# Mixer's middle: logits in head pairs, convolution steps of 512 columns, channel sums added off TensorE

**Trace summary.** How to read it: one execution, slowest core, us unless ns; L and a number is a source line. 1 busy time by engine, 2 the same in 40 slices (tenths; PEclk the granted TensorE clock), 3 DMA queues, 4 the chain that set the end, 5 groups by cost and what they waited for, 6 DMA issues and landing times.

```text
span 644.1 us, 12498 instructions
## 1 busy us (share of the span) xinstructions
PE 570.9 (89%) x4408; PEld 377.4 (59%) x4411; DVE 346.7 (54%) x852; ACT 223.5 (35%) x420; POOL 292.7 (45%) x468
## 2 busy tenths in 40 slices
PE   2899999999999998999999986887698888988981
PEld 2677788877666675877788833443344444444430
DVE  4518999999979897359613386111121122112156
ACT  6445333244755674464334121111011111111222
POOL 5344344459997431344570004544244444454431
PEclk9999999999999999899999789899899999999996
DMA  9132732622222006820849889999999999999963
GB/s 299 36 106 67 224 103 66 141 66 67 66 66 66 1 1 203 320 104 28 325 154 385 287 312 389 376 411 404 409 408 383 407 409 407 407 408 406 400 271 131
DMA packets 66549, 153.24 MB, mean 238 GB/s; under 512 B 14066, under 2 KB 30450, under 8 KB 66510
## 3 DMA queue, kind: packets, MB, share of 16 engines
q1 hardware_dynamic: 61246, 144.09, 60.8%
q0 software_dynamic: 5120, 8.13, 3.4%
q10 hardware_dynamic: 144, 0.52, 0.3%
HBM read 145.11 MB, written 16.27 MB: 251 GB/s over the span
## 4 chain that ended last, share of the span: by engine, by line
PE 65%; DVE 18%; DMA 8%; ACT 4%; issue 3%; POOL 1%; SPq 0%; DVEq 0%; POOLq 0%; ACTq 0%
PE bank L738 28%; PE bank L1058 15%; PE bank L1078 8%; DVE bm L1523 5%; DVE m L1522 4%; DMA region<-in_w_e_down 3%; DVE conv_buf L1514 3%; PE bank L816 2%; PE bank L1022 2%; PE bank L849 2%; DMA region<-expert_rows 1%; PE bank L965 1%; PE bank L837 1%; PE bank L1068 1%; DVE mask_b L1806 1%
## 5 line engine op out<-in xcount | busy, mean ns | idle before, releaser
L595 POOL TENSOR_TENSOR w_part<-region,w_part 128x1024 fp32r<-128x1024 f32 (+1 forms) x52 | 109.7, 2110 | 145.2 <-ACT w_part L1147 145.2
L738 PE MATMUL bank<-h_hi,w_part 128*128 128x512 f32 (+1 forms) x528 | 173.0, 397 | 1.7 <-DVE h_lo L1472 1.7
L738 PEld LDWEIGHTS bank<-h_hi,w_part 128*128 128x128 f32 (+1 forms) x528 | 98.0, 186 | 28.4 <-issue 4.9
L738 PE MATMUL bank<-h_lo,w_part 128*128 128x512 f32 (+1 forms) x264 | 103.1, 390 | 0.0
L1058 PE MATMUL bank<-region,kT 128*32 128x256 f32 x1408 | 86.6, 401 | 10.7 <-DMA region<-in_w_e_up 6.0
L1806 DVE TENSOR_TENSOR mask_b<-mask_b,bank 128x128 f32<-128x128 f32 x30 | 8.6, 288 | 151.4 <-ACT mask_b L1404 151.4
L1147 ACT ACTIVATE w_part<-region 128x1024 fp32r<-128x1024 f32 (+1 forms) x52 | 48.0, 925 | 104.5 <-PE bank L738 104.4
L645 POOL TENSOR_TENSOR carrier<-mhalf 128x1 f32<-128x1 f32 x183 | 33.9, 203 | 104.4 <-ACT qT L1409 87.3
L1058 PEld LDWEIGHTS bank<-region,kT 128*32 128x32 f32 x1408 | 49.0, 115 | 53.2 <-issue 23.7
L1557 DVE SCALAR_TENSOR_TENSOR bank<-glu,cv,bank 128x256 f32<-128x256 f32 x196 | 78.6, 479 | 0.0
L738 PEld LDWEIGHTS bank<-h_lo,w_part 128*128 128x128 f32 (+1 forms) x264 | 49.1, 186 | 9.6
(11 more groups left out here) (287 smaller groups left out, 876.7 us busy)
## 6 DMA issues: line engine op xcount, KB each, us to landing
region<-in_w_e_gate SPq DMA_DIRECT2D x44, 512.0 KB, 14.3
region<-in_w_e_up SPq DMA_DIRECT2D x44, 512.0 KB, 14.9
region<-in_w_e_down SPq DMA_DIRECT2D x22, 1024.0 KB, 18.6
region<-in_w_in SPq DMA_DIRECT2D x16, 1024.0 KB, 6.1
gates<-in_w_e_gate SPq DMA_DIRECT2D x20, 512.0 KB
gates<-in_w_e_up SPq DMA_DIRECT2D x20, 512.0 KB
conv_buf<-in_w_e_down SPq DMA_DIRECT2D x8, 1024.0 KB
expert_rows<-glu SPq DMA_DIRECT2D x1, 4096.0 KB, 19.6
```

Source lines behind the costliest of these rows:

```text
L595: g.tensor_tensor(unit_part(u, 1), unit_raw(u), unit_part(u, 0).bitcast(F32), ALU.subtract)\
L738: last = mm(out_, a_parts[p], b_parts[q], start=start and x_ == 0, stop=stop and x_ == 2)
```

**Old kernel.**

| | before |
|---|---|
| time, median of 3 | 647.61 us (645.27 to 648.2) |
| profiled execution, its own time | 645.91 us |
| its span in the profile | 644.1 us |
| busy over the span, TensorE | 570.9 us (89%) |
| VectorE | 346.7 us (54%) |
| ScalarE | 223.5 us (35%) |
| GpSimd | 292.7 us (45%) |

**Reference program.**

```python
CONV_CH, CONV_WIDTH, N_HEADS, HEAD_DIM, N_KV = 512, 31, 8, 64, 2

def conv_branch(u, conv_w, conv_b, ln_g, ln_b, w_o):
    a, gate = jnp.split(u, 2, axis=-1)
    v = a * jax.nn.sigmoid(gate)
    v = lax.conv_general_dilated(v, conv_w[:, None, :], window_strides=(1,),
        padding=[(CONV_WIDTH - 1, 0)], dimension_numbers=('NWC', 'WIO', 'NWC'),
        feature_group_count=CONV_CH) + conv_b
    v = jax.nn.silu(layer_norm(v, ln_g, ln_b))      # over the 512 channels
    return v @ w_o

# in sparse_attention, for each block of 128 queries:
logits = jnp.einsum('bqgrd,bqkgd->bqgrk', qg, k_sel) * (HEAD_DIM ** -0.5) + bias
p = jax.nn.softmax(jnp.where(valid, logits, -jnp.inf), axis=-1)

# in mixer:
merged = jax.nn.sigmoid(gc) * y_conv + jax.nn.sigmoid(ga) * y_attn
return merged @ w_out
```

**Change tried.**

- The four heads of a round share two banks (2 and 3) in place of three; a pair's logits are started together, and each bank is written again only after VectorE has read it.
- The convolution takes a tap over all 512 columns in one instruction. Two sums run side by side in banks 5 and 4: for the first two channel blocks one bank each; for the third and fourth the taps are divided between both banks, and one more instruction adds them.
- GpSimd adds the first three channel blocks, VectorE the fourth; the mean is then one product of the ones with that sum. The squares are added by VectorE in three instructions, and the variance is one product for each 128 columns.
- rstd is spread after AO0 + 3 in place of AO0 + 4; a sigmoid over four chunks of gates, a split of a weight unit, and the last convolution steps stand elsewhere in their engines' order.

```diff
...
         score, work = bm[:, 2, :], bm[:, 3, :]
+        chan_sum = work
         ring = bm
...
         FREE0 = 20
+        WHOLE = 3 * TAPS + 1
+        ALL_OPS = WHOLE + TAPS - POOL_TAPS + 1
...
                         .then_inc(S["lnstd_ready"], 1)
+                if u == NPROJ - 1:
+                    pool.wait_ge(S["conv_step"], WHOLE)
+                    link(g.tensor_tensor(chan_sum, yv[:, 0, :], yv[:, 1, :], ALU.add))
+                    g.tensor_tensor(chan_sum, chan_sum, yv[:, 2, :], ALU.add).then_inc(S["part_sum"], 1)
             assert pool_taps == POOL_TAPS
...
                         pe.wait_ge(S["lg_done"], 4 * i)
-                    if r == 3:
-                        pe.wait_ge(S["lg_done"], 4 * i + 1)
-                    mm(bank[2 + r % 3][:, 0:n], ident_b[:], mask_b[:, MOFF[b]:MOFF[b] + n], start=True, stop=False)
+                    if r >= 2:
+                        pe.wait_ge(S["lg_done"], 4 * i + r - 1)
+                    mm(bank[2 + r % 2][:, 0:n], ident_b[:], mask_b[:, MOFF[b]:MOFF[b] + n], start=True, stop=False)
                 for r in heads:
...
                     lo = HEAD_DIM * (h % 2)
-                    mm(bank[2 + r % 3][:, 0:n], qT[lo:lo + HEAD_DIM, h // 2, b * P:(b + 1) * P],
+                    mm(bank[2 + r % 2][:, 0:n], qT[lo:lo + HEAD_DIM, h // 2, b * P:(b + 1) * P],
                        kT[lo:lo + HEAD_DIM, gr, 0:n], start=False, stop=True).then_inc(S["qk_mm"], 1)
...
-            logits(0, (0, 1, 2))
+            logits(0, (0, 1))
             project(FREE0 - 1)
             fill(2)
-            logits(0, (3,))
+            logits(0, (2, 3))
             fill(14)
...
                 if i + 1 < len(attn):
-                    logits(i + 1, (0, 1, 2))
+                    logits(i + 1, (0, 1))
                 fill(steps_at[i][0])
                 if i + 1 < len(attn):
-                    logits(i + 1, (3,))
+                    logits(i + 1, (2, 3))
                 for s in range(b + 1):
...
                 pe.wait_ge(S["conv_ready"], 1)
-                pe.wait_ge(S["conv_pool"], POOL_TAPS)
-                for c in range(CC):
-                    last = mm(bank[6][:], ones[:], yv[:, c, :], start=(c == 0), stop=(c == CC - 1))
-                last.then_inc(S["ln_mm"], 1)
+                mm(bank[6][:], ones[:], chan_sum, start=True, stop=True).then_inc(S["ln_mm"], 1)
...
-                pe.wait_ge(S["sq_ready"], CC)
+                pe.wait_ge(S["sq_sum"], 1)
                 for b in range(TB):
-                    for c in range(CC):
-                        last = mm(bank[7][:, b:b + 1], sT[:, c, b * P:(b + 1) * P], ones[:, 0:1],
-                                  start=(c == 0), stop=(c == CC - 1))
+                    last = mm(bank[7][:, b:b + 1], chan_sum[:, b * P:(b + 1) * P], ones[:, 0:1], start=True, stop=True)
                 last.then_inc(S["ln_mm"], 1)
...
                     channel_variance()
-                if u == AO0 + 4:
+                if u == AO0 + 3:
                     spread_rstd()
...
             attn_high(0)
+            split_hi(AO0)
             attn_high(1)
-            gate(gB[:, 4:8, :], 25)
-            split_hi(AO0)
             split_hi(AO0 + 1)
...
             split_hi(AO0 + 2)
+            gate(gB[:, 4:8, :], 25)
             split_hi(AO0 + 3)
...
-            HALF = T // 2
-            taps_done = [0]
-            acc = bank[5]
-            def conv_half(n, hf):
-                c, j = divmod(n, TAPS)
-                if c == CC - 1:
-                    j += POOL_TAPS
-                cols = slice(hf * HALF, (hf + 1) * HALF)
-                shifted = glu[:, c, hf * HALF + j:(hf + 1) * HALF + j]
-                out_ = acc[:, cols] if j < TAPS - 1 else yv[:, c, cols]
-                so_far = yv[:, c, cols] if c == CC - 1 and j == POOL_TAPS else acc[:, cols]
-                if n:
-                    dve.wait_ge(S["conv_step"], 2 * n + hf - 1)
-                if c == CC - 1 and j == POOL_TAPS and hf == 0:
+            ops_done = [0]
+            acc = (bank[5][:], bank[4][:])
+            def conv_op(n):
+                half = n % 2
+                if n < 2 * TAPS:
+                    c, j, first = half, n // 2, n < 2
+                else:
+                    c, base, behind = (2, 2 * TAPS, 0) if n < WHOLE else (CC - 1, WHOLE, POOL_TAPS)
+                    taps = TAPS - behind
+                    m = n - base
+                    half = m % 2
+                    j = behind + m // 2 + half * ((taps + 1) // 2)
+                    first = m < 2
+                    if m == taps:
+                        dve.wait_ge(S["conv_step"], n)
+                        v.tensor_tensor(yv[:, c, :], yv[:, c, :], acc[0], ALU.add)\
+                            .then_inc(S["conv_step"], 1)
+                        return
+                if n >= 2:
+                    dve.wait_ge(S["conv_step"], n if n == WHOLE else n - 1)
+                if n == WHOLE:
                     dve.wait_ge(S["conv_pool"], POOL_TAPS)
+                shifted = glu[:, c, j:j + T]
                 if j == 0:
-                    ins = v.tensor_scalar(out_, shifted, cv[:, c, 0:1], cv[:, c, TAPS:TAPS + 1], ALU.mult, ALU.add)
+                    ins = v.tensor_scalar(acc[half], shifted, cv[:, c, 0:1], cv[:, c, TAPS:TAPS + 1], ALU.mult, ALU.add)
+                elif first and half:
+                    ins = v.tensor_scalar(acc[1], shifted, cv[:, c, j:j + 1], None, ALU.mult)
                 else:
-                    ins = v.scalar_tensor_tensor(out_, shifted, cv[:, c, j:j + 1], so_far, ALU.mult, ALU.add)
+                    so_far = yv[:, c, :] if n == WHOLE else acc[half]
+                    ins = v.scalar_tensor_tensor(yv[:, c, :] if j == TAPS - 1 else acc[half], shifted, cv[:, c, j:j + 1], so_far,
+                                                 ALU.mult, ALU.add)
                 ins.then_inc(S["conv_step"], 1)
-            def conv_piece(taps):
-                for n in range(taps_done[0], taps_done[0] + taps):
-                    for hf in range(2):
-                        conv_half(n, hf)
-                taps_done[0] += taps
+            def conv_piece(ops):
+                for n in range(ops_done[0], ops_done[0] + ops):
+                    conv_op(n)
+                ops_done[0] += ops
...
                     dve.wait_ge(S["qk_mm"], 4 * i + r + 1)
-                    v.tensor_tensor_reduce(out=prob[i % 2][:, r, 0:n], in0=bank[2 + r % 3][:, 0:n],
+                    v.tensor_tensor_reduce(out=prob[i % 2][:, r, 0:n], in0=bank[2 + r % 2][:, 0:n],
                                            in1=descending(bias[:, 4 * gr + r, 0:n]), scale=1.0, scalar=NEG, op0=ALU.add, op1=ALU.max,
...
-            taps_at = ((2, 4, 2), (1, 3, 0), (4, 4, 4), (2, 4, 3), (0, 8, 1), (2, 7, 3), (3, 13, 13))
-            taps_first, taps_last = 14, 9
-            assert taps_first + sum(sum(t) for t in taps_at) + taps_last == CC * TAPS - POOL_TAPS
+            ops_at = ((2, 5, 2), (1, 3, 0), (4, 5, 4), (2, 5, 3), (0, 9, 1), (2, 8, 3), (3, 11, 11))
+            ops_first, ops_last = 16, (4, 4)
+            assert ops_first + sum(sum(t) for t in ops_at) + sum(ops_last) == ALL_OPS
...
             logits_out(0, (0, 1, 2, 3))
-            conv_piece(taps_first)
+            conv_piece(ops_first)
             inverse_sums(0)
             for i in range(len(attn) - 1):
-                logits_out(i + 1, (0, 1, 2))
-                conv_piece(taps_at[i][0])
-                logits_out(i + 1, (3,))
-                conv_piece(taps_at[i][1])
+                logits_out(i + 1, (0, 1))
+                conv_piece(ops_at[i][0])
+                logits_out(i + 1, (2, 3))
+                conv_piece(ops_at[i][1])
                 inverse_sums(i + 1)
-                conv_piece(taps_at[i][2])
+                conv_piece(ops_at[i][2])
                 outputs_out(i)
-            conv_piece(taps_last)
-            dve.wait_ge(S["conv_step"], 2 * (CC * TAPS - POOL_TAPS))
-            v.memset(m8[:], 0.0).then_inc(S["conv_ready"], 1)
-            v.memset(no_rows, 0.0).then_inc(S["zeros_ready"], 1)
+            conv_piece(ops_last[0])
             outputs_out(len(attn) - 1)
             attn_low(0)
+            conv_piece(ops_last[1])
             attn_low(1)
+            dve.wait_ge(S["conv_step"], ALL_OPS)
+            dve.wait_ge(S["part_sum"], 1)
+            v.tensor_tensor(chan_sum, chan_sum, yv[:, CC - 1, :], ALU.add).then_inc(S["conv_ready"], 1)
+            v.memset(no_rows, 0.0).then_inc(S["zeros_ready"], 1)
...
             attn_branch(0)
+            for c in range(1, CC):
+                dve.wait_ge(S["sq_ready"], c + 1)
+                ins = v.tensor_tensor(chan_sum, chan_sum if c > 1 else sT[:, 0, :], sT[:, c, :], ALU.add)
+                if c < CC - 1:
+                    link(ins)
+            ins.then_inc(S["sq_sum"], 1)
             attn_branch(1)
...
             v.tensor_scalar(ss[:, 2, :], bank[7][:, 0:TB], 1.0 / C, EPS, ALU.mult, ALU.add)\
```

(4 more changed lines are left out.)

**Outcome.** Run time went down by 1.0%.

| | before | after |
|---|---|---|
| time, median | 647.9 us (4 runs) | 639.72 us (4 runs, 638.64 to 644.77) |
| ratio | | 0.9895, 95% interval 0.9863 to 0.9926 |
| span of the profiled execution | 644.1 us | 638.2 us |
| TensorE busy | 570.9 us | 562.5 us |
| VectorE busy | 346.7 us | 338.5 us |

The ratio makes the kernel faster by 6.8 us, 4.8 to 8.9 us by the interval. In the kernel after, L820 and L824 are the mask and logit products, L746 the projections and branch products, L884 the mean, L890 the variance, L1572 a convolution step, L1658 the adds of the squares.

What follows compares the result with a forecast made beforehand. TensorE was taken to set the pace where the change acts, its savings carried to the end in full: 0.5 + 2.75 + 2.6 + 1.6 - 0.4 - 0.7 = 6.35 us, 647.6 to about 641.3 us, range 637 to 646.

Steps and rivals of the forecast that it cites:

- Passes of the channel mean: Between the units, channel sums: eight TensorE passes taking 3.67 us become two, about 2.75 us less.
- Passes of the variance: Between the units: 32 one-column TensorE passes taking 3.64 us become eight, 2.6 us less.
- The clock coming back: Granted clock was 0.95 over a 31.4 us stretch, units behind the variance ran slowly; about 1.6 us expected back.
- Before 252.6 us I expect nothing: Up to the branches TensorE, busy 101.36 of 102.80 us, sets the pace, so no gain was forecast there.
- VectorE gets back some 18 us, but TensorE is not waiting for it: Convolution, 106 taps: 512-column steps at 0.62 us replace 0.79 a tap, freeing VectorE without direct gain for TensorE.
- The idle time ahead of the mean: End of the middle, held by the last attention outputs: 1.82 us idle ahead of the channel sums shrinks by about 0.5.
- Waiting for the squares: Behind one branch product: three dependent VectorE adds of about 0.7 us each make TensorE wait some 0.4 us.
- Wait for the last weight split: ScalarE runs SiLUs before splitting the last attention weight: the 0.66 us wait stays and grows by perhaps 0.7.
- The rival, 1.5 us in each of seven rounds: Logits, two banks for four heads: TensorE waits for VectorE's evictions, 10.5 us, giving 651.8 us; chance of slower 0.06.

**Why the prediction was right, and where it was not.**

The forecast was 641.3 us, in a range of 637 to 646; the kernel took 639.72 us, against 647.9 before (6.8 us less by the ratio of 0.9895). The main cause is as forecast: behind the middle (the attention rounds from 150 to 252.6 us) TensorE sets the pace, and the change takes instructions of the channel mean and the variance off it. From its last projection step to the first convolution output unit, TensorE took 29.46 us instead of 34.45: 5.0 us of the 6.9 that the traces show. The sums alone did not give this. The shorter convolution on VectorE was needed too, and another 1.9 us came from the middle, where nothing was forecast.

- **Passes of the channel mean, forecast 2.75 us.** The mean went from 3.11 us (start to the next product) to 0.53: 2.6. With the one product made four times, TensorE was 2.6 us later at the first convolution unit, and nothing else moved.
- **Passes of the variance, forecast 2.6 us.** From 3.50 to 0.91 us: 2.6. Made four times, they cost 2.7.
- **The clock coming back, forecast 1.6 us.** Before, the lower level of 0.50 cost about 1.7 us at the end of the variance and behind it; after, the clock was 1.00. With the variance's products alone made four times it fell again, and 24 products behind them took 7.33 instead of 5.74 us. The part was right as a size. What was missed is how easily it turns round: with the sums moved off TensorE but the convolution still in halves, VectorE was later, TensorE idled 2.87 us, and the clock fell behind that idle time; that kernel took 646.29 us, a ratio of 0.9983 to before (0.9955 to 1.001). With spare products filling the idle time the clock stayed at 1.00 and it took 643.3 us (0.9928, 0.9905 to 0.995).
- **"Before 252.6 us I expect nothing" is one step that failed.** The middle went from 104.2 to 102.3 us. It was called full since TensorE was busy 101.36 of 102.80 us; but a busy engine can have less work, and the change cut it: two heads with 64 partitions each, one on the lower and one on the upper half, run at once (a pair over 512 columns 1.13 us, a head alone 1.12), and heads in threes and ones left two of four without a partner. Only the logits put in pairs brought the middle to 102.4 us and the kernel to 644.65 us, a ratio of 0.9952 (0.9919 to 0.9986). The profile hid the gain: the profiled execution after lost 1.7 us to a low clock near 20 us, in code that is the same, so that the middle ended at 252.6 in both.
- **"VectorE gets back some 18 us, but TensorE is not waiting for it" is the other.** The size was too large: 0.62 us a step was read from the centring, which writes to SBUF, while a convolution step into a bank takes 0.68, and there are new adds; VectorE's busy time fell by 8.2 us. In the middle this bought nothing, and VectorE idles 7.76 us ahead of the last attention output. Behind it, the channel sum waits for VectorE. With the sums moved but the convolution in halves, VectorE had no idle time from 236.0 us until that sum was done at 255.5; with the wide steps the sum was ready earlier and TensorE idled 1.34 us instead of 2.87. That is worth some 1.5 us directly, and the clock did not fall behind the shorter idle time, which was worth 3.2 us where spare products filled the gap.
- **The idle time ahead of the mean, forecast to shrink by 0.5 us.** It went from 1.82 to 1.34.
- **Waiting for the squares, forecast 0.4 us.** It was 1.16: the adds took 0.69 and 2.40 us for the expected three times 0.7. The mis-sized term costs 0.8 us.
- **Wait for the last weight split, forecast 0.7 us more.** It grew from 0.66 to 1.38, as forecast. Another 0.3 us came ahead of the first convolution unit: ScalarE splits that unit's weight behind its last SiLU, GpSimd ends the split at 281.94 us, and TensorE starts at 282.04, 0.29 us behind its last attention product. Spreading rstd a unit earlier bought little by the trace after, though it was not tried alone: ScalarE loads the SiLU's table at 272.65 us, behind a weight split that waited for the fifth attention weight unit (AO0 + 4).
- **The rival, 1.5 us in each of seven rounds.** TensorE's products stood idle for 1.0 us in all until VectorE had emptied a logit bank, and its weight loads for 0.6.

Terms from the two traces: 1.9 (pairs) + 0.5 + 2.6 + 2.6 + 1.7 (clock) = 9.3; less 1.3 (squares: the wait, and a slower restart), 0.7 and 0.3 = 7.0. From the first logits to the first convolution unit it measured 6.9, and the ratio says 6.8. That the forecast of 6.35 came so near is partly luck: the pairs it left out (1.9) and the waits it made too small (1.2) partly cancel.

**What to carry to other kernels.**

An engine that is busy all the time can still be given less to do: look for products that use half of the rows, and order them so that partners on the other half follow at once. When work moves off TensorE to an engine that delivers later, price the idle time twice: the wait, and the lower clock it can bring behind it; in a kernel whose clock fell behind such a wait, fourteen spare products in two waits were worth 3.2 us. And compare traces from a common event near the change, not from the start: a clock dip in shared code can hide a gain of the same size.

**What the runs showed of the hardware.**

- The granted clock can fall although the profile shows TensorE busy all the time. With 32 one-column instructions in the variance (3.6 us) it fell to 0.50, within them or up to 1.4 us behind, in all four traces that had them (the kernel before, the changed kernel with its sums put back on TensorE, the one with the variance's products made four times, and the one with only the logits in pairs); with eight it did not, in three traces of four; in the fourth, 2.87 us of idle time and a fall had gone ahead. The Trainium skill calls the gate two-valued, and describes one and the same kernel as varying from run to run, in "TensorE: Matmul & The Clock Gate", Part 1; the trace agrees with levels of 0.50 and 1.00 in the windows that lie within a dip or outside it.
- A fall of the clock near 20 us came in five of the eight profiled executions, in code that all share, and cost 1.5 to 1.7 us. Runs of one kernel spread accordingly: the ten of the kernel with only the sums moved went from 641.31 us at a mean granted clock of 0.973 to 648.84 us at 0.957.
- A multiply-add of 512 columns from and to a PSUM bank took 0.68 us back to back, one from a bank to SBUF 0.62. One with both inputs in SBUF took 0.76 us while GpSimd was idle; two of 256 columns took 1.26, 2.01 and 3.07 us together in three traces, the longer the more GpSimd worked beside them.
